# Order of the first loads, place of the layer-norm deviation, and joined closing of norms in a two-layer trunk

## The diff under test

The eight chunks of x of group 0 are issued from two queues (even ones SyncE, odd ones ScalarE); weight unit 0 is issued once chunk 3 has landed, unit 1 once chunk 7 has, unit 2 and the constants once x of group 1 has, and x of tile 1 after the first down product. In the mixer the layer-norm deviation ("vstat") moves from the first convolution piece to the second, the gating products begin at the piece of index 4, and for pieces without one the first level of the pooling windows comes ahead of the taps; the levels cover fewer columns. In the embedding the statistics lag by 3 pieces instead of 4, and in tile 1 the norm carried in is closed together with that of group 0 of the norm that follows.

```diff
@@ -330,25 +330,25 @@
                     nk, x = late.pop(0)
                     P.stat(nk, x)
                     if x == 7:
-                        if joined is not None:
-                            sum_up(joined)
-                            left += [(joined, c) for c in range(8)]
+                        if joined is not None and nk[3] == 0:
+                            other = joined()
+                            left += [(other, c) for c in range(8)]
                         P.rstd(nk)
-                        if joined is None:
+                        if nk[:3] != (0, L, "fin"):
                             left += [(nk, c) for c in range(8)]
                 P.put(*post[0])
                 squares.append(post[1])
                 if len(squares) > behind:
                     P.put(*squares.pop(0))
-                if g == 0:
-                    after_item(carry, d, 1 + t)
+                if g == 0 and t == 0:
+                    after_item(carry, d, 1)
                 for _ in range(2):
                     if left:
                         P.apply(*left.pop(0))
                 if between is not None:
                     between(g, d)
                 n += 1
-            if g == 0:
+            if g == 0 and t == 0:
                 finish(carry)
         while squares:
             P.put(*squares.pop(0))
@@ -381,7 +381,7 @@
         for i, j in enumerate(CONV_ORDER):
             for g in G:
                 key = (t, l, j, g)
-                gated = product_of_block(*sums.pop(0)) if i * len(G) + g > len(G) else None
+                gated = product_of_block(*sums.pop(0)) if i * len(G) + g > 3 else None
                 places = (P.bank(), P.bank(), P.bank(), P.bank())
                 pi, tb, wi, ta = P.tmp_p(), P.tmp_b(), P.window(), P.tmp_a()
                 P.put("cx", key, places, pi, tb, wi, ta)
@@ -390,7 +390,7 @@
                 P.put("cxpost", key, places, pi, tb, wi, ta)
                 if gated is not None:
                     P.put(*gated)
-                P.put("convpost", key, places, pi, tb, wi)
+                P.put("convpost", key, places, pi, tb, wi, gated is None)
                 P.put("u", (t, l, g, j), P.bank())
                 if g == last and j % 2 == 0:
                     P.give_back(("u", t, l, j // 2), ("u", (t, l, g, j)))
@@ -398,6 +398,7 @@
                     v_blocks(last)
                     finish(carry)
                     P.give_back(("v", t, l), ("v", (t, l, last, VB[t][last][-1][2])))
+                elif (i, g) == (0, 1):
                     P.put("vstat", (t, l))
                     if t == 1:
                         P.put("vn", (t, l, last, VB[t][last][-1][2]), 64)
@@ -470,7 +471,17 @@
                 P.put("square", (1, 0, "f0", 0), d)
 
         nxt = (lambda g: (t, l + 1, "f0", g)) if l < L - 1 else (lambda g: (t, L, "fin", g))
-        return update_stage(t, piece, nxt, 4, 1, carry, between, (1, 0, "f0", 0) if (t, l) == (0, L - 1) else None)
+        def next_tile():
+            sum_up((1, 0, "f0", 0))
+            return (1, 0, "f0", 0)
+
+        def last_group():
+            P.total(carry.nk)
+            P.rstd(carry.nk)
+            return carry.nk
+
+        joined = last_group if t == 1 else next_tile if l == L - 1 else None
+        return update_stage(t, piece, nxt, 3, 1, carry, between, joined)
 
     P.put("begin", 0)
     for g in range(2):
@@ -651,6 +662,9 @@
                 n = MG[t][g][1]
                 return early_1[:, c * n:(c + 1) * n] if g == 1 else R[:, 8 + c, 384:384 + 2 * n].bitcast(F32)
             return xT[:, c, xcols(t, g)]
+
+        def x_event(c, t, g):
+            return f"x_first{c}" if (t, g) == (0, 0) and c % 2 else f"x_in{c}_{g % 2}"
 
         def squares_at(nk):
             t, l, nm, g = nk
@@ -833,7 +847,10 @@
             b_free = {0: ("consts", 0), 1: ("consts", 0)}
             for it in order:
                 kind, key = it[0], it[1]
-                if kind == "square":
+                if kind == "xin" and key == (0, 0):
+                    for c in range(1, 8, 2):
+                        act.dma_start(out=xT[:, c, xcols(0, 0)], in_=x_d[:, c * MG[0][0][1]:(c + 1) * MG[0][0][1]]).then_inc(sig(x_event(c, 0, 0), (0, 0), 16), 16)
+                elif kind == "square":
                     t, l, nm, g = key
                     c = it[2]
                     if (t, g) == (1, 0):
@@ -843,7 +860,7 @@
                     if t == 1 and g > 0:
                         act.wait_ge(*at(f"x_early{c}_{g}", 0))
                     else:
-                        act.wait_ge(*at(f"x_in{c}_{g % 2}", (t, g)))
+                        act.wait_ge(*at(x_event(c, t, g), (t, g)))
                     act.activation(out=squares_at(key)[:, c, :], in_=x_for_norm(key, c), func=AF.Square).then_inc(sig("square", (key, c)), 1)
                 elif kind == "rstd":
                     t, l, nm, g = key
@@ -962,9 +979,9 @@
         def vector_program(e):
             dve = Lane(e, sems)
 
-            def pool_windows(key, it, pi, wi):
+            def first_level(key, wi):
                 t, l, j, g = key
-                n, npr = MG[t][g][1], MG[t][g][3]
+                npr = MG[t][g][3]
                 dve.wait_ge("pooled", level.get("pooled", 0))
                 dve.wait_ge("phist", level.get("phist", 0))
                 if g > 0:
@@ -976,14 +993,21 @@
                     dve.tensor_copy(out=xw[wi][:, 0:15], in_=hist_p[:, l, j, :]).then_inc(sig("phead", key), 1)
                 dve.wait_ge(*at("xccopy", key))
                 dve.wait_ge(*at("phead", key))
+                lo = 17 - 2 ** (j + 1)
+                dve.tensor_tensor(out=lev[0][:, lo:npr + 15], in0=xw[wi][:, lo:npr + 15], in1=xw[wi][:, lo - 1:npr + 14], op=ALU.add).then_inc(sig("plev", (key, 0, 1)), 1)
+
+            def windows(key, pi, wi):
+                t, l, j, g = key
+                n, npr = MG[t][g][1], MG[t][g][3]
+                dve.wait_ge(*at("plev", (key, 0, 1)))
                 if key in pooled_before:
                     dve.wait_ge(*at("pc", pooled_before[key]))
                 win = 2 ** (j + 1)
                 parts = [(0, npr, xw[wi], npr + 15, 15, 1)] + ([(npr, n, xcs[:, j, :], 304, 240, 16)] if n > npr else [])
                 for i, (a, z, xin, tot, o, sh) in enumerate(parts):
-                    cur = xin
-                    for m in range(1, j + 2):
-                        kk, lo = 2 ** (m - 1) * sh, (2 ** m - 1) * sh
+                    cur = lev[0] if i == 0 else xin
+                    for m in range(2 if i == 0 else 1, j + 2):
+                        kk, lo = 2 ** (m - 1) * sh, o - (2 ** (j + 1) - 2 ** m) * sh
                         dst = lev[(m - 1) % 2]
                         dve.wait_ge("pooled", level.get("pooled", 0))
                         dve.tensor_tensor(out=dst[:, lo:tot], in0=cur[:, lo:tot], in1=cur[:, lo - kk:tot - kk], op=ALU.add).then_inc(sig("plev", (key, i, m)), 1)
@@ -1102,8 +1126,10 @@
                 elif kind == "convpost":
                     t, l, j, g = key
                     c0, n, _, npr = MG[t][g]
-                    places, pi, tb_i, wi = it[2:6]
+                    places, pi, tb_i, wi, early = it[2:7]
                     tb = tmpB[tb_i]
+                    if early:
+                        first_level(key, wi)
                     parts = [(0, npr, cinp, 2 + c0, 1)] + ([(npr, n, cins[:, j, :], 32, 16)] if n > npr else [])
                     dve.wait_ge(*at("cin", key))
                     dve.wait_ge(*at("chead", (t, l, j)))
@@ -1120,7 +1146,9 @@
                     dve.tensor_tensor(out=R[:, 8 + j, cols(t, g)], in0=tb[:, :n], in1=banks[places[3]][:, :n], op=ALU.mult).then_inc(sig("ybin", key), 1)
                     if g == len(MG[t]) - 1:
                         dve.tensor_copy(out=hist_c[:, l, j, :], in_=cinp[:, 1024:1026]).then_inc(sig("chist", (t, l, j)), 1)
-                    pool_windows(key, it, pi, wi)
+                    if not early:
+                        first_level(key, wi)
+                    windows(key, pi, wi)
                 elif kind == "sgpost":
                     t, l, g, j = key
                     n, npr = MG[t][g][1], MG[t][g][3]
@@ -1175,8 +1203,10 @@
                     l, name, parts = P.units[key]
                     size = unit_size(parts)
                     src = w_d[unit_start[key]:unit_start[key] + 128 * size].rearrange("(p e) -> p e", p=128)
-                    if key == 2:
-                        pool.wait_ge(*at("x_in7_0", (0, 0)))
+                    if key < 2:
+                        pool.wait_ge(*at(x_event(3 + 4 * key, 0, 0), (0, 0)))
+                    elif key == 2:
+                        pool.wait_ge(*at(x_event(7, 0, 1), (0, 1)))
                     pool.dma_start(out=ring[:, P.offset[key]:P.offset[key] + size], in_=src).then_inc(sig(f"w{key % NLAND}", key, 16), 16)
                 elif kind == "constants":
```

(7 more changed lines are left out.)

## The computation

```python
def rmsnorm(x, g):
    y = xf * lax.rsqrt(jnp.mean(xf * xf, axis=-1, keepdims=True) + EPS)
    return y * g

def trunk_layer(x, p, conv_buf, pool_buf, start, w):
    h = rmsnorm(x, w['g_ffn1'])
    x = x + 0.5 * swiglu(h, w['w_ffn1_up'], w['w_ffn1_down'])
    h = rmsnorm(x, w['g_mix'])
    z = h @ w['w_in']
    u_a, v_a, b_gate, c_gate, x_b, x_c, gates = jnp.split(z, SPLITS, axis=-1)
    u_a = gelu(u_a)
    v_a = layernorm(gelu(v_a), w['a_ln_g'], w['a_ln_b'])      # mean and deviation over 512 channels
    y_a = chunk_spatial_gate(u_a, v_a, w['a_ws'], w['a_bs']) @ w['a_out']
    y_b = (b_gate * short_conv(c_gate * x_b)) @ w['b_out']    # 3 taps
    y_c = (pooled_windows_of_2_4_8_16(x_c) @ c_w * c_scale) @ w['c_out']
    x = x + (g0 * y_a + g1 * y_b + g2 * y_c) @ w['w_o']       # g: sigmoid of gates
    h = rmsnorm(x, w['g_ffn2'])
    x = x + 0.5 * swiglu(h, w['w_ffn2_up'], w['w_ffn2_down'])
    h = rmsnorm(x, w['g_ple'])
    x = x + sigmoid(h @ w['w_ple_gate']) * (p @ w['w_ple_proj'])   # "embedding"
    return x, ...
```

## The kernel as it stood

| | before |
| --- | --- |
| median of 3 runs | 3175.42 us |
| the profiled execution | 3174.73 us |
| its span, slowest core | 3173.2 us |
| TensorE busy | 3090.7 us (97%) |
| VectorE busy | 1272.5 us (40%) |
| ScalarE busy | 933.9 us (29%) |
| DMA, mean | 79 GB/s |
| TensorE's share of the chain that ended last | 86% |

### One profiled run, no edit

The page is one execution under the profiler, slowest core; times in us unless marked ns, Lnnn a source line. Parts: engine busy times, 40 slices in busy tenths (PEclk is TensorE's granted clock), DMA queues, the critical chain, the costliest instruction groups (busy, mean ns, idle before and its releaser), DMA issues.

```text
span 3173.2 us, 48187 instructions; the slowest of 8 cores (3169.8 to 3173.2 us)
## 1 busy us (share of the span) xinstructions
PE 3090.7 (97%) x17152; PEld 1672.1 (53%) x17152; DVE 1272.5 (40%) x2316; ACT 933.9 (29%) x1739; POOL 201.5 (6%) x409
## 2 busy tenths in 40 slices
PE   7999999999999999999999999999989999999997
PEld 3444444444444444444566556666656655666664
DVE  2226543126114744125522574522352247553226
ACT  3115323115113423113411432311251144232114
POOL 1000000000000000000000000000000000000000
PEclk9999999999999999999999999999999999999999
DMA  9554345443543445545744443544435434445441
GB/s 179 84 88 67 61 69 93 79 79 60 86 81 61 70 63 90 87 78 104 156 79 77 68 72 51 90 74 76 69 59 84 69 66 66 68 69 87 73 68 57
DMA packets 71654, 250.18 MB, mean 79 GB/s; under 512 B 10304, under 2 KB 20608, under 8 KB 68864
## 3 DMA queue, kind: packets, MB, share of 16 engines
q0 software_dynamic: 51888, 222.98, 43.7%
q1 hardware_dynamic: 19536, 24.12, 2.5%
HBM read 459.93 MB, written 10.10 MB: 148 GB/s over the span
## 4 chain that ended last, share of the span: by engine, by line
PE 86%; DVE 7%; ACT 3%; issue 3%; DMA 0%; DVEq 0%; SPq 0%; ACTq 0%; POOL 0%; POOLq 0%
PE bank L101 86%; DVE sb_hT L110 2%; ACT L104 1%; DVE sb_lev L107 1%; DVE sb_tmpA L107 1%; DVE sb_tmpB L110 1%; DVE sb_xT L110 1%; ACT sb_hT L104 1%; ACT sb_rstd L104 0%; DMA sb_xT<-x 0%; ACT sb_tmpA L104 0%; DVE sb_xT L107 0%; ACT sb_R L104 0%; ACT sb_tmpB L104 0%; DVEq L98 0%
## 5 line engine op out<-in xcount | busy, mean ns | idle before, releaser
L101 PE MATMUL bank<-sb_hT,sb_ring 128*128 128x512 bf16 (+2 forms) x11200 | 2078.2, 343 | 36.1 <-DVE sb_hT L110 12.3
L101 PEld LDWEIGHTS bank<-sb_hT,sb_ring 128*128 128x128 bf16 x11200 | 1095.7, 98 | 954.0 <-issue 63.2
L101 PE MATMUL bank<-sb_R,sb_ring 128*128 128x512 bf16 (+2 forms) x5120 | 967.2, 342 | 0.0
L104 ACT ACTIVATE sb_tmpA<-bank 128x512 f32<-128x512 f32 (+2 forms) x800 | 416.8, 522 | 1357.1 <-PE bank L101 1348.1
L101 PEld LDWEIGHTS bank<-sb_R,sb_ring 128*128 128x128 bf16 x5120 | 499.9, 98 | 412.4 <-issue 1.4
L107 DVE TENSOR_TENSOR sb_R<-sb_tmpA,bank 128x512 bf16<-128x512 f32 (+2 forms) x440 | 261.1, 594 | 961.3 <-PE bank L101 904.6
L125 POOL DMA_DIRECT2D sb_ring<-weights x352 | 186.6, 535 | 2823.9 <-PE bank L101 2696.0
L104 ACT ACTIVATE sb_hT<-sb_xT 128x512 bf16<-128x512 f32 (+2 forms) x236 | 130.7, 558 | 528.9 <-DVE sb_xT L110 442.3
L107 DVE TENSOR_TENSOR sb_tmpA<-sb_tmpA,bank 128x512 f32<-128x512 f32 (+2 forms) x240 | 142.1, 592 | 226.5 <-PE bank L101 152.4
L110 DVE SCALAR_TENSOR_TENSOR sb_xT<-bank,sb_xT 128x320 f32<-128x320 f32 (+2 forms) x160 | 95.5, 597 | 303.4 <-PE bank L101 303.4
L110 DVE SCALAR_TENSOR_TENSOR sb_hT<-sb_xT,sb_vec_sb,sb_rstd 128x512 bf16<-128x512 f32 (+2 forms) x304 | 180.7, 655 | 56.9 <-ACT sb_rstd L104 56.9
(11 more groups left out here) (84 smaller groups left out, 726.7 us busy)
## 6 DMA issues: line engine op xcount, KB each, us to landing
sb_ring<-weights POOLq DMA_DIRECT2D x220, 512.0 KB, 6.5
sb_ring<-weights POOLq DMA_DIRECT2D x64, 704.0 KB, 7.5
sb_ring<-weights POOLq DMA_DIRECT2D x48, 768.0 KB, 10.3
sb_ring<-weights POOLq DMA_DIRECT2D x20, 1024.0 KB, 9.8
sb_xT<-x SPq DMA_DIRECT2D x16, 256.0 KB, 12.8
y<-sb_xT SPq DMA_DIRECT2D x16, 256.0 KB, 4.3
sb_xT<-x SPq DMA_DIRECT2D x16, 192.0 KB, 15.2
y<-sb_xT SPq DMA_DIRECT2D x16, 192.0 KB, 1.9
```

What stands on the lines that cost most here:

```text
L101: return QUIET if self.e is None else self.e.matmul(*a, **k)
L104: return QUIET if self.e is None else self.e.activation(**k)
```

## Forecast, written ahead of the run

The prediction took TensorE, busy for 97% of the span, as the bound; start 6, mixer of tile 1 5 and embedding of tile 1 2 summed to 13 us off 3175.4, so 3163 us, range 3155 to 3170.

## On the chip

New time over old: 1.0041, so close to no change.

| | before | after |
| --- | --- | --- |
| median | 3175.39 us | 3188.24 us (3186.35 to 3190.07, 6 runs) |
| ratio to before | 1 | 1.0041, 95% interval 1.0030 to 1.0051 |
| the profiled execution | 3174.73 us | 3188.14 us |
| its span, slowest core | 3173.2 us (core 5) | 3186.6 us (core 7) |
| spans of the eight cores | 3169.8 to 3173.2 us | 3177.0 to 3186.6 us |

The changed kernel is slower by 12.9 us. In some executions the cores of one die or of both showed a lower granted clock and took longer; all times and ratios given are those of the other executions. From the profile page of the changed kernel, slowest core: busy time and count of each engine, and ScalarE's table loads (count, busy us, mean ns, idle before).

The account below looks back on a forecast made before the run.

Parts of the forecast that it names:

- I expect 2.5 us back in each of two layers: Mixer of tile 1: ScalarE's deviation one piece later ends TensorE's waits of 2.8 and 1.3 us; 5 us in all.
- The start: Before the first product: x issued first from two queues, first product near 17 us instead of 23.01; 6 us gained.
- "just" in time: At the start: weight unit 0, asked for at about 7 us, should just be there for the first product near 17 us.
- The embedding: Embedding of tile 1: joined norm closings save a pair of table loads; net 1 us per layer, 2 us in all.
- The small terms: Shorter lag of the embedding's statistics and earlier first window level in the mixer, both counted as nothing.
- The other side: Weight unit 0 only at about 25 us, start loses 2, joined norms 3 a layer, mixer gains 3: about 3180 us.

## Looking back

### Why the prediction was wrong

The prediction was 3163 us, 13 us faster; the kernel took 3188.2 us, 12.9 us slower.

**The main cause.** In tile 1 the change normalises the blocks of v one convolution piece later, but still begins the gating products that read them at the piece of index 4. TensorE takes its work in the order of the list, so it stood still in front of these products for 7.2 us in each layer, and part of the products behind each standstill ran at 1.2 GHz. The two stages grew from 102.5 and 102.6 us to 113.6 and 112.5 us on the slowest core, +21.1 us. With the gating of tile 1 begun one piece later, and nothing else, the changed kernel took 3171.0 us: the stages fell to 101.5 and 101.2 us and the granted clock in them rose from 0.92 and 0.95 to 1.00. With the mixer part made alone on the kernel before, the time was 3195.7 and 3196.2 us, so neither the start nor the embedding is needed for the loss.

**The step that failed: the mixer, "I expect 2.5 us back in each of two layers".** The step took TensorE's waits of 2.8 and 1.3 us for VectorE's products to come from ScalarE's deviation, which stands ahead of a copy that VectorE needs, and held that one piece later it would be out of the way. Those two waits are gone. But the prediction left out who reads the moved work, and that cost the 21.1 us. It followed the deviation to the engine that it held up and not to its consumers. The diff itself held the sign: the condition for the gating went from `> len(G)` to `> 3`, one later for tile 0 with its two groups, and unchanged for tile 1 with its three. Tile 0 had no wait for normalised blocks; tile 1 had five in each layer. The gain itself was not there either. VectorE stood still for 3.72 us behind the deviation before the change and for 3.74 us one piece later after it. With the gating of tile 1 begun one piece later TensorE's waits in the stage added up to 6.1 us, as before the change, and a layer's mixer took 515.1 to 515.8 us in place of 515.6 to 515.9 us: a few tenths of a microsecond, where 2.5 were forecast. With the deviation alone put back it took 512.9 to 513.4 us. In the changed kernel, behind VectorE's window work in the second piece, ScalarE waited 3.83 us for the deviation's sums, then loaded a table for 1.28 us, and TensorE waited 2.38 us for the copy behind them. The Trainium skill, page "PSUM — Partial Sum Buffer", section "Engine vs sequencer instructions", says that the queues of ScalarE and VectorE are strictly first in, first out. In these rows ScalarE did nothing for 3.83 us with that copy standing behind the deviation in its list, which agrees.

**The clock was not in the sum.** It is about half of the stages' loss on the slowest core. In the first layer's stage waits grew by 4.4 us and the busy time of the same 602 products by 6.75 us; in the second layer's by 5.5 and 4.1 us. It also spreads the cores: all eight run the same order of work, yet the first layer's stage took 109.1 to 113.6 us (102.3 to 102.5 before). It is not the only spread: the mixer of tile 0 began at 255.8 to 261.5 us, depending on the core (261.1 to 261.9 before), because of the new start. Together they took the spans from a spread of 3.4 us to one of 9.6 us; with the gating of tile 1 begun one piece later, where the stages agree within 0.2 us, 7.8 us are left. The metric is the slowest core, so it pays the worst draw of both.

**The start: right mechanism, too large a term.** 6 us were forecast. The square of the last chunk and the norm did move up, x of group 0 had landed by about 13 us, and the first product came at 17.7 to 19.4 us instead of 22.8 to 23.6 us. But the prediction let weight unit 0 arrive "just" in time. It was asked for at 8.96 us and not at 7, and TensorE waited 4.02 us for it on the slowest core, and 3.15 us more for later units. The mixer of tile 0 began only 0.4 to 5.4 us earlier, depending on the core, and 2.1 us earlier on the slowest.

**The embedding: right direction, too small a term.** 2 us were forecast for tile 1. It gave 1.6 us in the first layer (with the FFN behind it) and 3.3 us in the second, 4.9 us in all. From tile 0, which the prediction had at nothing, another 2.5 us came between the two slowest cores, but only 0.9 us as a mean of all eight. The waits in the last stretch fell from 13.0 to 9.8 us. The closings that were joined account for 2.6 us of that (1.99, 1.03 and 0.86 us became 1.32 us); no run has the shorter lag and the joined closing apart.

**The small terms.** The first window level ahead of the taps was counted as nothing. The window change helps: with the deviation put back alone, the stages of tile 1 took 100.1 us against 102.5 before. The later gating of tile 0, not in the sum either, costs 1.3 us a layer there.

**The other side.** The way named to a slower time (late weights and a busy VectorE in the embedding, 3180 us) was not the one that happened: weight unit 0 was late, but landed at about 18.9 us and not at 25, and the embedding gained.

### What to carry to other kernels

When one piece of work moves later in a fixed order, list every reader of its result on every engine and check that each moves too, in each tile shape by itself; a threshold that reads "one later" for two groups may be "the same" for three. TensorE's waits are to be priced with the clock: a standstill of a few microseconds inside a dense stage cost as much again in slower products, and not the same on each core. Moving work off a stage's critical piece gains nothing where the piece behind it is as critical: the same engine stood still for the same 3.7 us one piece later. Delaying transfers to favour another is worth what arrives in time at the end of the chain: here x came 5.6 us earlier and the weights became the last to arrive.

### What the runs showed of the hardware

- A standstill of 2.4 us was followed by products at the lower clock: on the slowest core the piece that began behind the 2.38 us wait took 8.34 us, against 6.67 us for the same 40 products at full clock. With the same 2.4 us wait and the gating of tile 1 begun one piece later the slowest core kept a granted clock of 1.00 through the stage. Whether a given wait costs clock was thus not fixed by its length alone.
- The lower clock came back several times in one stage: five stretches of 10 us in a row had 0.79 to 0.85, although TensorE was 100% busy in the last of them.
- A table load took 1.28 us and the next activation followed within 0.02 us (load at 1811.15, activation at 1812.44). The Trainium skill, page "ScalarE: Activation LUTs", section "What ACT_TABLE_LOAD costs", has the same 1283 ns, and adds about 1380 ns of drain. No such time shows in these rows: in front of the next load of this stretch (1816.28) the tap of 0.33 us had begun at 1815.93.
